# Transposing decayed keys and normalised outputs of the second mixer by DMA

### What does this kernel compute?

```
q_e = qc * jnp.exp(b)
k_e = kc * jnp.exp(-b)
k_s = kc * jnp.exp(b_last - b)
att = jnp.where(causal, jnp.einsum('bnhid,bnhjd->bnhij', q_e, k_e), 0.0)
o_intra = jnp.einsum('bnhij,bnhjv->bnhiv', att, vc)
inc = jnp.einsum('bnhjd,bnhjv->bnhdv', k_s, vc)
...
o = o_intra + jnp.einsum('bnhid,bnhdv->bnhiv', q_e, states)
...
o_b = rms_norm(o_b.astype(x.dtype), b_out_norm_w[layer]).reshape(bsz, t, B_V_WIDTH)
o_b = o_b * jax.nn.silu(b_gate)
y_b = jnp.einsum('bte,ed->btd', o_b, w_b_proj[layer])
merged = jax.nn.sigmoid(m_a) * y_a + jax.nn.sigmoid(m_b) * y_b
x = x + jnp.einsum('btd,de->bte', merged, w_out[layer])
```

### What does the change do?

The keys of a whole group (eight 128x128 tiles, 256 KB) are transposed by one DMA from SBUF to SBUF, issued by SyncE once KE is written; the copies by ScalarE are gone, and `inc` waits for the DMA. The outputs of a block (eight tiles, 256 KB) are transposed by one DMA into a new buffer OBT, from which VectorE reads; in the last group this stays with TensorE. The new DMAs stand in SyncE's program as the diff shows: the keys' at the beginning of a group, behind the stores and loads of the group before.

```diff
...
@@ -187,7 +188,7 @@
         VB = [r1b[:, 0, 0:1024], r1b[:, 0, 1024:2048], r1b[:, 1, 0:1024]]
         QE = r1b[:, 1, 1024:2048].rearrange("p (h t) -> p h t", h=4)
         KE = r1b[:, 2, 0:1024].rearrange("p (h t) -> p h t", h=4)
-        KTOK = [r1b[:, 2, 1024:1536], r1b[:, 2, 1536:2048]]
+        KTOK = r1b[:, 2, 1024:2048].rearrange("p (h b d) -> p h b d", h=4, b=2)
         C = R2[:, 0:2, :].rearrange("p a (h n) -> p (a h) n", h=2)
         EB = R2[:, 2, :].rearrange("p (h t) -> p h t", h=4)
         WO = RA[:, 0:8192].rearrange("p (u k c) -> p u k c", u=2, k=8)
@@ -248,7 +249,7 @@
 
             def claim_tp(freed_by, count):
 
-                if tp_freed[0] is not None and tp_freed[0] != ("v_oT", tp_freed[0][1]) or freed_by == "a_kT":
+                if tp_freed[0] is not None and tp_freed[0] != ("v_oT", tp_freed[0][1]):
                     e.wait_ge(s[tp_freed[0][0]], tp_freed[0][1])
                 tp_freed[0] = (freed_by, count)
 
@@ -453,12 +454,6 @@
                     m = e.matmul(att4[:, h, :], lhsT=KE[:, h, tok(n % 2)], rhs=QE[:, h, tok(n % 2)], start=True, stop=True)
                 m.then_inc(s["p_att"], 1)
 
-            def kT(n):
-                claim_tp("a_kT", n + 1)
-                for h in range(4):
-                    m = e.transpose(out=tp8[:, h, :], in_=KE[:, h, tok(n % 2)], identity=ident[:])
-                m.then_inc(s["p_kT"], 1)
-
             def o(n):
                 e.wait_ge(s["v_atm"], n + 1)
                 if n % 2 == 1:
@@ -475,12 +470,12 @@
                 if n == NBLK - 1:
                     return
                 if pair == 0:
-                    e.wait_ge(s["a_kT"], n + 1)
+                    e.wait_ge(s["dkT"], 16 * (n // 2 + 1))
                 else:
                     e.wait_ge(s["v_inc"], 2 * n + 1)
                 for hh in range(2):
                     h = 2 * pair + hh
-                    m = e.matmul(pk4[:, hh * 256:(hh + 1) * 256], lhsT=KTOK[n % 2][:, h * 128:(h + 1) * 128],
+                    m = e.matmul(pk4[:, hh * 256:(hh + 1) * 256], lhsT=KTOK[:, h, n % 2, :],
                                  rhs=VB[n % 3][:, h * 256:(h + 1) * 256], start=True, stop=True)
                 m.then_inc(s["p_inc"], 1)
 
@@ -580,7 +575,6 @@
                 if logs:
                     LOW((g + 1) // 2)
                 att(n0)
-                kT(n0)
                 GB(2 * g)
                 o(n0)
                 inc(n0, 0)
@@ -595,19 +589,20 @@
                 else:
                     YA(2 * NG - 1)
                 att(n1)
-                kT(n1)
                 MB(2 * g)
                 o(n1)
                 inc(n1, 0)
                 MB(2 * g + 1)
                 inc(n1, 1)
-                obT(n0)
                 if nxt:
                     V(n0 + 2)
                     V(n0 + 3)
+                else:
+                    obT(n0)
                 if g:
                     OUT(n0 - 2)
-                obT(n1)
+                if not nxt:
+                    obT(n1)
                 if g:
                     OUT(n0 - 1)
                 if nxt:
@@ -774,7 +769,8 @@
                 e.wait_ge(s["p_KE"], g + 1)
                 e.wait_ge(s["a_enb"], g + 1)
                 if g > 0:
-                    e.wait_ge(s["p_kT"], 2 * g)
+                    e.wait_ge(s["p_att"], 2 * g)
+                    e.wait_ge(s["dkT"], 16 * g)
                 t0 = (g % 2) * 256
                 e.tensor_tensor(out=KE, in0=quad(("KE", g)), in1=C[:, :, t0:t0 + 256], op=ALU.mult).then_inc(s["v_ke"], 1)
 
@@ -814,10 +810,13 @@
 
             def obT(n):
                 g, b = n // 2, n % 2
-                e.wait_ge(s["p_ob"], n + 1)
+                if g == NG - 1:
+                    e.wait_ge(s["p_ob"], b + 1)
+                else:
+                    e.wait_ge(s["dob%d" % b], 16 * (g + 1))
                 if b == 0:
                     e.wait_ge(s["v_sgb"], 2 * g + 2)
-                t2 = tp8.rearrange("p (h t) i -> p h t i", t=2)
+                t2 = (tp8 if g == NG - 1 else OBT[b][:]).rearrange("p (h t) i -> p h t i", t=2)
                 o2 = gr(g).rearrange("p (h t) n -> p h t n", t=2)
                 for half in range(2):
                     m = e.scalar_tensor_tensor(out=o2[:, :, half, tok(b)], in0=t2[:, :, half, :], scalar=bnwT[:, half:half + 1],
@@ -1111,12 +1110,6 @@
                     e.wait_ge(s["p_inc"], 2 * (n - 2))
                 e.activation(out=VB[n % 3], in_=bank(("V", n))[:], func=AF.Copy).then_inc(s["a_V"], 1)
 
-            def kT(n):
-                e.wait_ge(s["p_kT"], n + 1)
-                if n >= 2:
-                    e.wait_ge(s["p_inc"], 2 * (n - 1))
-                e.activation(out=KTOK[n % 2], in_=tp8[:, 0:4, :], func=AF.Copy).then_inc(s["a_kT"], 1)
-
             def sq_o(n):
                 e.wait_ge(s["p_o"], n + 1)
                 if n > 0:
@@ -1466,6 +1457,20 @@
                 e.dma_start(out=hr(g, True).rearrange("p k t -> p (k t)"), in_=hscr[g]
                             ).then_inc(s["dh%d" % ((g + NG) % RING)], 16)
 
+            def kT(g):
+                e.wait_ge(s["v_ke"], g + 1)
+                if g > 0:
+                    e.wait_ge(s["p_inc"], 4 * g)
+                e.dma_start_transpose(out=KTOK.rearrange("p h b d -> p (h b) d"), in_=KE.rearrange("p h t -> p (h t)")
+                                      ).then_inc(s["dkT"], 16)
+
+            def obT(n):
+                b = n % 2
+                e.wait_ge(s["v_ob"], n + 1)
+                if n >= 2:
+                    e.wait_ge(s["v_obT"], n - 1)
+                e.dma_start_transpose(out=OBT[b][:], in_=OB[b]).then_inc(s["dob%d" % b], 16)
+
             def y_store(i):
                 e.wait_ge(s["v_ya"], i + 1)
                 e.dma_start(out=yscr[i], in_=YS[i % 2][:].rearrange("p c t -> p (c t)")).then_inc(s["dys%d" % (i % 2)], 16)
@@ -1540,16 +1545,24 @@
                     e.dma_start(out=fnw_bc[:], in_=fnorm_w.partition_broadcast(128)).then_inc(s["dlate"], 16)
             h_reload(3)
             for g in range(NG):
+                last = g == NG - 1
+                kT(g)
                 if g == 0:
                     y_store(2 * NG - 2)
                     y_load(0)
+                else:
+                    y_load(2 * g)
+                if not last:
+                    obT(2 * g)
+                if g == 0:
                     y_store(2 * NG - 1)
                     y_load(1)
                 else:
-                    y_load(2 * g)
                     y_load(2 * g + 1)
                 if g + 4 < NG:
                     h_reload(g + 4)
+                if not last:
+                    obT(2 * g + 1)
                 if g:
                     c_store(2 * g - 2)
                     c_load(2 * g)
```

More of the change, by code:

```diff
@@ L29 @@
 SEM_NAMES = (
-    "dx0 dx1 dx2 dconst dpos0 dpos1 dnw dgup dlate dlow dkv dtab dcs0 dcs1 dsw dswk dhs0 dhs1 dhs2 dhs3 dh0 dh1 dh2 dh3 "
+    "dx0 dx1 dx2 dconst dpos0 dpos1 dnw dgup dlate dlow dkv dtab dcs0 dcs1 dsw dswk dkT dob0 dob1 dhs0 dhs1 dhs2 dhs3 dh0 dh1 dh2 dh3 "
     "dys0 dys1 dyl0 dyl1 dxb0 dxb1 dst0 dst1 "
     "p_hT p_Q p_KV p_GA p_MA p_YA p_sc p_pv p_oT p_LOW p_GK p_QE p_KE p_V p_GB p_MB p_YB p_OUT "
-    "p_att p_kT p_o p_inc p_ob "
+    "p_att p_o p_inc p_ob "
     "v_set v_tab v_var v_h v_rqB v_rqA v_rkB v_kv v_msk v_den v_rec v_on v_sga v_oT v_ya "
     "v_low v_scan v_qe v_ke v_atm v_vo v_ob v_sgb v_inc v_obT v_yb v_mrg v_cadd v_vc v_fin "
-    "a_tab a_sinkexp a_sq a_hT a_exp a_tga a_tma a_gk a_ln a_dec a_eb a_enb a_V a_kT a_sqo a_tgb a_tmb a_csq "
+    "a_tab a_sinkexp a_sq a_hT a_exp a_tga a_tma a_gk a_ln a_dec a_eb a_enb a_V a_sqo a_tgb a_tmb a_csq "
     "g_set g_sel g_rs g_T g_K g_rso g_S g_mrg g_rc"
@@ L166, in build @@
         neghalf = sb("neghalf", [128, 4], F32)
+        OBT = [sb("obt%d" % i, [128, 8, 128], BF16) for i in range(2)]
         epsb = sb("epsb", [128, 1], F32)
```

### What did one profiled run look like?

One profiled execution on the slowest core, in us unless ns is written; L12 is line 12 of the kernel. 1 busy time (PEld: TensorE's weight loads), 2 busy tenths in 40 slices (PEclk: granted clock), 3 DMA queues, 4 the chain that ended last, 5 costly groups with the idle time before them and its releaser, 6 DMA issues.

```text
span 763.2 us, 16402 instructions; the slowest of 8 cores (760.3 to 763.2 us)
## 1 busy us (share of the span) xinstructions
PE 700.3 (92%) x6336; PEld 550.3 (72%) x6336; DVE 425.0 (56%) x666; ACT 275.4 (36%) x419; POOL 187.7 (25%) x152
## 2 busy tenths in 40 slices
PE   1638699999999999999999999999999999999993
PEld 0527588888888888868878759687587776886961
DVE  5446567676767676636443555255544545544454
ACT  3123344444444443345232532315423254232321
POOL 3033102021303030311051322413315033160420
PEclk9959999999999999999999999999999999999998
DMA  9999623349623233399982013130030210301112
GB/s 203 201 221 215 144 81 101 90 101 188 141 91 96 69 97 96 88 185 180 175 163 53 15 56 99 43 118 20 30 125 15 84 42 15 125 15 58 69 70 109
DMA packets 33102, 77.94 MB, mean 102 GB/s; under 512 B 4593, under 2 KB 7153, under 8 KB 33026
## 3 DMA queue, kind: packets, MB, share of 16 engines
q1 hardware_dynamic: 22050, 55.37, 24.4%
q0 software_dynamic: 10976, 21.53, 18.7%
HBM read 71.41 MB, written 17.56 MB: 117 GB/s over the span
## 4 chain that ended last, share of the span: by engine, by line
PE 83%; DMA 5%; DVE 4%; issue 4%; ACT 3%; SPq 1%; POOL 0%; DVEq 0%; POOLq 0%; ACTq 0%
PE bigB L264 29%; PE bigA L264 27%; PE bigA L274 7%; PE bigB L274 6%; PE ps L315 2%; DMA ws<-w_units 2%; PE pk L327 2%; DMA r<-r 1%; PE tp L338 1%; PE bigA L380 1%; DMA ro<-ro 1%; DVE r L635 1%; PE ps L469 1%; PE tp L492 1%; PE ps L471 1%
## 5 line engine op out<-in xcount | busy, mean ns | idle before, releaser
L264 PE MATMUL bigB<-hR,ws 128*128 128x256 bf16 x1600 | 186.2, 276 | 0.0
L264 PE MATMUL bigA<-hR,ws 128*128 128x256 bf16 x1472 | 171.1, 275 | 6.1 <-DMA ws<-w_units 4.4
L264 PEld LDWEIGHTS bigB<-hR,ws 128*128 128x128 bf16 x1600 | 156.2, 99 | 22.9 <-issue 3.6
L264 PEld LDWEIGHTS bigA<-hR,ws 128*128 128x128 bf16 x1472 | 143.5, 99 | 27.0 <-issue 8.6
L1058 ACT ACTIVATE ra<-ps 128x1024 bf16<-128x1024 f32 x60 | 61.3, 1021 | 82.0 <-PE ps L315 82.0
L1287 POOL TENSOR_TENSOR ra<-r 128x1024 bf16<-128x1024 f32 x16 | 37.6, 2348 | 152.4 <-DMA r<-r 141.1
L264 PE MATMUL bigB<-GR,ws 128*128 128x256 bf16 x544 | 63.8, 277 | 1.4 <-DVE GR L812 1.0
L264 PEld LDWEIGHTS bigB<-GR,ws 128*128 128x128 bf16 x544 | 53.6, 99 | 10.3 <-issue 3.5
L715 DVE TENSOR_TENSOR ra<-ra,maskF 128x1024 bf16<-128x1024 bf16 x60 | 54.0, 900 | 11.9 <-ACT ra L1058 11.8
L264 PE MATMUL bigA<-GR,ws 128*128 128x256 bf16 x480 | 54.9, 273 | 1.3 <-DVE GR L823 0.8
L264 PEld LDWEIGHTS bigA<-GR,ws 128*128 128x128 bf16 x480 | 46.4, 98 | 8.1 <-issue 2.8
(11 more groups left out here) (165 smaller groups left out, 1030.9 us busy)
## 6 DMA issues: line engine op xcount, KB each, us to landing
ws<-w_units POOLq DMA_DIRECT2D x18, 1024.0 KB, 16.4
x<-x SPq DMA_DIRECT2D x27, 512.0 KB, 4.1
r<-r SPq DMA_DIRECT2D x64, 128.0 KB, 2.3
out<-x SPq DMA_DIRECT2D x15, 512.0 KB, 3.2
hscr<-hR SPq DMA_DIRECT2D x8, 512.0 KB, 3.8
yscr<-ys SPq DMA_DIRECT2D x16, 256.0 KB, 3.2
hR<-hscr SPq DMA_DIRECT2D x8, 512.0 KB, 4.4
ys<-yscr SPq DMA_DIRECT2D x16, 256.0 KB, 2.6
```

Source lines behind the costliest of these rows:

```text
L264: m = e.matmul(p[:, c * 256:(c + 1) * 256], lhsT=w[:, k, c * 128:(c + 1) * 128], rhs=src[:, k, :], start=(k == 0), stop=(k == 7))
```

### What were the times without the change?

| | |
|---|---|
| time, median of 3 runs | 765.95 us (765.53 to 766.55) |
| profiled execution | 764.77 us, span of its slowest core 763.2 us |
| busy share of the span | PE 92%, DVE 56%, ACT 36%, POOL 25% |
| mean granted TensorE clock of the cores | 0.975 to 0.981 |
| chain that ended last | PE 83%, DMA 5%, DVE 4%, issue 4%, ACT 3% |

### What did the forecast say?

TensorE, without gaps, was taken to bound the second mixer. The sum was 765.95 - 9.9 for transposes removed + 24 for waits on keys = 780 us, 8 in 10 between 760 and 806, slower 0.78.

### Faster or slower?

The edit cost 3.2% of the run time.

The kernel after the change takes 790.81 us (median of four runs; 789.27 in the fastest) where the kernel before takes 766.25: a ratio of 1.0319 (95% interval 1.0302 to 1.0336). Of either kernel's four runs one, in which one die's cores ran slower, is left out of the ratio. The profiled execution took 791.15 us, with spans of 779.8 to 788.9 us and mean granted clocks of 0.956 to 0.969 (before 0.975 to 0.981).

The account below looks back on a forecast made before the run.

Parts of the forecast that it names:

- TensorE bounds the second mixer: Second mixer: TensorE has no gaps, so work taken off it comes off the end and a wait goes onto it.
- 176 transposes are worth 9.9 us: Second mixer, TensorE: removing 16 x 4 key and 14 x 8 output transposes at 0.056 us each saves 9.9 us.
- The key transpose is issued behind a load of x and lands too late from the third group on: 24 us: SyncE's in-order program: TensorE waits 4 to 5 us in four groups, 2 to 3 us in two, about 24 us.
- Landing was estimated at 6 to 7 us from issue: Key transpose behind a 512 KB load of x: 6 to 7 us to land; a plain 256 KB transfer takes 2.5.
- the slack, given as 2.1 us: In the group shown: about 2.1 us between the load of x's own issue and the first product needing transposed keys.
- The outputs' transposes have 8 us of slack and cost nothing: Second mixer: the outputs' transposes by DMA have 8 us or more of slack and should cost nothing.
- The price of a wait was taken as its length: Second mixer: a wait put into TensorE's stream goes onto the end; about 24 us of waits added 24 us.

### Why the prediction had the direction right and the place wrong

The main cause of the loss is that the first group's transposes run beside the weight loads on the same DMA engines. The first key transpose (256 KB) was issued at 368.4 us behind three 1 MB weight loads, issued from 360.1 us on, and landed after 16.7 us, and TensorE, which had no gaps before, stood still for 10.6 us. With two of the three loads issued later it landed in 6.8 us and the wait was 0.8 us. With the first group's transposes left on TensorE the kernel took 773.8 us instead of 790.8 (before: 766.3), so 17 of the 24.6 us lost are the first group's.

The forecast was 780 us (760 to 806), slower with a chance of 0.78; measured 790.8. Point by point:

- **TensorE bounds the second mixer, and 176 transposes are worth 9.9 us.** The bound held: waits put into its stream came out at the end. What is gained is less than the sum: with the first group on TensorE and the later keys issued earlier, 8.6 us of transposes were still off it and the time fell by about 3.3 us. The slower clock takes 3.3 us of the rest: on that kernel's slowest core two stretches of 32 products took 5.32 us instead of 3.65, which no core before has in those groups. VectorE's read of the outputs got slower (0.74 to 1.37 us in the mean), which makes TensorE wait 0.2 to 0.5 us in most groups, 1.5 us in all; what is left was not taken apart.
- **The key transpose is issued behind a load of x and lands too late from the third group on: 24 us.** The mechanism was right, the size was not. Landing was estimated at 6 to 7 us from issue, and was 4.1 in the median; the slack, given as 2.1 us, is 2.4 by the forecast's own rows (566.99 less 564.26 and 0.33). The waits were 1.3 to 1.5 us in the third, fifth and seventh groups, 3.5 in the eighth, and none in the fourth and sixth, where the low-rank product gives time: 7.5 us in all. Issuing the keys ahead of that load removed all of these waits and, with the first group on TensorE, took the kernel from 773.8 to 763.7 us, so they and what follows from them are worth 10 us. The Trainium skill's Advanced Engine Details and Errata, X-Bar Transpose (TRN2), says that such transposes are as fast as regular DMAs. The trace agrees where little else runs: 2.7 us in the median for an output transpose and 2.8 for a plain load of the same size.
- **The outputs' transposes have 8 us of slack and cost nothing.** This is the step that failed outright, with the silence on the first group's keys. Slack was read in a late group, where the DMA engines are nearly idle and where it holds (after the change the second output transpose of the fifth group landed 8.6 us before VectorE read it), and carried over to the first. There the second output transpose, beside two more 1 MB weight loads, took 13.8 us; VectorE waited 10.2 us for it and TensorE 4.7 us behind VectorE. (No run moved these two loads alone; with the three earlier loads reduced to one, and these two in place, the transpose still took 14.9 us.) The page before already showed the DMA engines at 9 and 8 tenths in the two slices from 363 to 401 us. The Trainium skill's DMA: Bandwidth & Descriptors, Issuing engines are not separate DMA queues, says that transfers started by SyncE and by GpSimd run on the same 16 DMA engines and interleave; the trace agrees, with an output transpose that lands in 13.8 us beside such loads and in 2.7 us in the median.
- **The price of a wait was taken as its length.** It was more. On the slowest core after the change the waits named add to 24.4 us (18.2 for keys, 6.2 behind VectorE), less 9.9 gained gives 14.5, but the same core's span grew by 25.9. The slower clock makes up most of the difference. Five rows of 32 products, which take 3.66 us at full clock, are long on that core, and none is in the kernel before on the same core:

```profile
385.63 5.36 PE L265 MATMUL bigB<-hR,ws 128*128 128x256 bf16 x32
422.15 5.83 PE L265 MATMUL bigB<-GR,ws 128*128 128x256 bf16 x32 [4.74 <-DVE r L765]
442.90 5.32 PE L265 MATMUL bigB<-GR,ws 128*128 128x256 bf16 x32 [0.52 <-DVE GR L808]
641.72 5.29 PE L265 MATMUL bigB<-GR,ws 128*128 128x256 bf16 x32 [0.52 <-DVE GR L808]
735.38 6.25 PE L265 MATMUL bigA<-hR,ws 128*128 128x256 bf16 x32
```

The granted clock over these rows was 0.58 to 0.69, and together they are 9.8 us too long, which with the 14.5 makes 24.3 of the 25.9 us. The first, second and fifth follow the waits of 10.6, 4.7 and 3.5 us; the third and fourth follow waits of half a microsecond, and why the clock fell there is open.

So a time 10 us from the forecast came from an overestimate of one cost (24 us forecast, about 10 found) and two omitted ones, the weight loads and the clock. That it came out so near is in part luck: with the first group left on TensorE, where the forecast's own mechanism works alone, the kernel took only 7.5 us more than before.

### What carries over to other kernels?

Before work is moved to DMA, look at each of its issues in the slice in which it will fall: the share of the DMA engines there, and what large loads were issued in the 20 us before, also from other engines' queues. A median landing time does not hold for the one transfer that meets them, and here TensorE, which sets the time, paid for that one in full, and again in clock. Where a transfer is waited for, place it in its issuing program before anything that waits for a store, and leave the crowded stage on the old path.

### What did the runs show of the hardware beyond that?

Issuing a DMA transpose of eight tiles occupies SyncE's queue for 1.24 us, against 0.33 us for a plain load of x (in the fifth group after the change, issued at 581.66 and 581.17 us).

VectorE's multiplication of the outputs, the same shape from PSUM and from the new SBUF buffer, in the kernel after (busy us, mean ns):

```profile
L822 DVE SCALAR_TENSOR_TENSOR GR<-obt,cst_sb,GR 128x512 bf16<-128x512 bf16 x28 | 37.3, 1370 | 10.2 <-DMA obt<-ro 10.2
L822 DVE SCALAR_TENSOR_TENSOR GR<-tp,cst_sb,GR 128x512 bf16<-128x512 bf16 x4 | 2.8, 743 | 0.0
```

The timeline of the kernel with the first group on TensorE and the later keys issued earlier shows when it is slow:

```profile
441.78 1.90 POOL L1320 TENSOR_TENSOR S_b<-S_f,dec 128x1024 bf16<-128x1024 f32 x1 [1.09 <-DVE S_f L818]
442.63 3.91 DVE L837 SCALAR_TENSOR_TENSOR GR<-obt,cst_sb,GR 128x512 bf16<-128x512 bf16 x2
443.64 2.35 POOL L1321 TENSOR_TENSOR S_f<-S_f,dec 128x1024 f32<-128x1024 f32 x1
...
452.65 1.41 DVE L837 SCALAR_TENSOR_TENSOR GR<-obt,cst_sb,GR 128x512 bf16<-128x512 bf16 x2
```

Two of them take 3.91 us while GpSimd updates the state, and 1.41 us when it does not; GpSimd's second update takes 2.35 instead of 1.90 us. From PSUM, in the kernel before, two of them took 1.40 us beside the same updates, which then both took 1.90 us (from 585.17 and 584.32 us). The Trainium skill's SBUF — State Buffer, SBUF: two separate sides, says that a VectorE operation with two SBUF inputs contends with a GpSimd operation that reads SBUF, through a port pair that one of them holds at a time. The rows agree with it; no run here took GpSimd's work away to show it alone.
